# Hybrid trunk step on one core: the indexer's products issued for two heads at a time, in the two row halves of the array

### What does this kernel compute?

```python
def trunk_layer(x, pos, lw, past):
    h = rms_norm(x, norm1)
    proj = jnp.einsum('btd,de->bte', h, w_in)            # 2048 -> 7264 columns
    aq, ak, av, iq, ik, iw, bq, bk, bv, cz, cxbc, cdt = jnp.split(proj, SPLIT_OFFSETS, axis=-1)
    ...
    x = x + jnp.einsum('bte,ed->btd', mix, w_out)
    u = jax.nn.relu(jnp.einsum('btd,df->btf', rms_norm(x, norm2), w_up))
    x = x + jnp.einsum('btf,fd->btd', jnp.square(u), w_down)

def dsa_select_attend(q, qi, wi, k, v, ki, limit, topk):
    idx_logits = jnp.einsum('bqhd,bsd->bqhs', qi, ki).astype(jnp.float32) * IDX_DIM ** -0.5
    score = jnp.einsum('bqhs,bqh->bqs', jax.nn.relu(idx_logits), wi.astype(jnp.float32))
    score = jnp.where(admissible[None, None, :], score, -jnp.inf)
    _, sel = lax.top_k(score, topk)
    ...
```

### Which lines change?

Heads h and h + 1 are issued together, in the slot that was that of head h; the slot of h + 1 has no step of the indexer. The two products of 256 columns come first (rows 0 to 63 into one bank, rows 64 to 127 into the next), then the two of 128 columns. The sample's products alternate between the row halves in the same way, in the slot of the last pair of four. All steps that are dated from the last head come one slot earlier. The arithmetic, the number of products and their shapes stay the same; ScalarE and VectorE follow the same due slots, so they get two heads every second slot.

```diff
     for h in range(IDX_HEADS):
-        due["ip", h] = after(3) + 3 + h
+        due["ip", h] = after(3) + 3 + h // 2 * 2
...
-                for h in range(IDX_HEADS):
+                halves = (slice(0, 64), slice(64, 128))
+                for h in range(0, IDX_HEADS, 2):
                     yield due["ip", h]
...
-                    r = slice(64 * (h % 2), 64 * (h % 2) + 64)
-                    keys = SM if h % 2 == 0 else IKD
-                    q = IQ[r, h // 2, :]
-                    free_bank(pe, l, ("ip", h))
-                    apart(pe)
-                    out = mb(("ip", h))
-                    pe.matmul(out[:, 0:SEQ], q[:, P:SEQ], keys[r, 0:SEQ], start=True, stop=True)
-                    mm = pe.matmul(out[:, SEQ:SEQ + P], q[:, 0:P], keys[r, 0:P], start=True, stop=True)
-                    done_filling(mm, ("ip", h))
-                    if h % 4 != 3:
+                    q = IQ[:, h // 2, :]
+                    for odd in range(2):
+                        free_bank(pe, l, ("ip", h + odd))
+                        apart(pe)
+                    for odd, keys in enumerate((SM, IKD)):
+                        r = halves[odd]
+                        pe.matmul(mb(("ip", h + odd))[:, 0:SEQ], q[r, P:SEQ], keys[r, 0:SEQ], start=True, stop=True)
+                    for odd, keys in enumerate((SM, IKD)):
+                        r, key = halves[odd], ("ip", h + odd)
+                        done_filling(pe.matmul(mb(key)[:, SEQ:SEQ + P], q[r, 0:P], keys[r, 0:P], start=True, stop=True), key)
+                    if h % 4 != 2:
                         continue
...
-                        r = slice(64 * odd, 64 * odd + 64)
-                        keys = IKD if odd else SM
-                        for i in range(2):
-                            out = mb(key)[0:DEC_SEQ, 192 * i:192 * i + 192]
-                            q = IQ[r, h // 2 - 1 + i, SEQ:TOK]
-                            pe.matmul(out[:, 0:PAST], q, IKC[r, :], start=True, stop=True)
-                            mm = pe.matmul(out[:, PAST:192], q, keys[r, SEQ:TOK], start=True, stop=True)
-                        done_filling(mm, key)
+                    for i in range(2):
+                        q = IQ[:, h // 2 - 1 + i, SEQ:TOK]
+                        at = 192 * i
+                        for odd in range(2):
+                            r, key = halves[odd], ("is", h // 2 - 1 + odd)
+                            pe.matmul(mb(key)[0:DEC_SEQ, at:at + PAST], q[r], IKC[r, :], start=True, stop=True)
+                        for odd, keys in enumerate((SM, IKD)):
+                            r, key = halves[odd], ("is", h // 2 - 1 + odd)
+                            mm = pe.matmul(mb(key)[0:DEC_SEQ, at + PAST:at + 192], q[r], keys[r, SEQ:TOK], start=True, stop=True)
+                            if i:
+                                done_filling(mm, key)
```

More of the change, by code:

```diff
@@ L865, in mixers @@
+                    if h % 4 != 2:
                         continue
                     for odd in range(2):
-                        key = ("is", h // 2 - 1 + odd)
-                        free_bank(pe, l, key)
+                        free_bank(pe, l, ("is", h // 2 - 1 + odd))
                         apart(pe)
-                        r = slice(64 * odd, 64 * odd + 64)
-                        keys = IKD if odd else SM
-                        for i in range(2):
-                            out = mb(key)[0:DEC_SEQ, 192 * i:192 * i + 192]
-                            q = IQ[r, h // 2 - 1 + i, SEQ:TOK]
-                            pe.matmul(out[:, 0:PAST], q, IKC[r, :], start=True, stop=True)
-                            mm = pe.matmul(out[:, PAST:192], q, keys[r, SEQ:TOK], start=True, stop=True)
```

### What did one profiled run look like?

The page is one execution under the profiler, slowest core; times in us unless marked ns, Lnnn a source line. Parts: engine busy times, 40 slices in busy tenths (PEclk is TensorE's granted clock), DMA queues, the critical chain, the costliest instruction groups (busy, mean ns, idle before and its releaser), DMA issues.

```text
span 3140.2 us, 52610 instructions
## 1 busy us (share of the span) xinstructions
PE 3084.0 (98%) x20829; PEld 3037.7 (97%) x20829; DVE 1713.8 (55%) x2127; ACT 1156.1 (37%) x1381; POOL 136.9 (4%) x115
## 2 busy tenths in 40 slices
PE   5999999999999999999999999999999999999998
PEld 5999999999999999999999999999999999999998
DVE  4566577765444445444646747777644444444544
ACT  3334553343333333233433345433433333333333
POOL 4000000020000000000110000001100000000001
PEclk8999999999999999999999999999999999999998
DMA  5535443345444454454444444334444544544542
GB/s 172 172 115 158 132 141 94 111 145 150 151 147 149 151 147 147 150 150 147 151 144 141 145 138 132 118 97 139 147 149 148 151 150 147 149 152 147 149 151 88
DMA packets 233861, 444.41 MB, mean 142 GB/s; under 512 B 23072, under 2 KB 23520, under 8 KB 233424
## 3 DMA queue, kind: packets, MB, share of 16 engines
q1 hardware_dynamic: 228320, 426.37, 44.9%
q0 software_dynamic: 5424, 16.43, 1.6%
HBM read 430.94 MB, written 12.85 MB: 141 GB/s over the span
## 4 chain that ended last, share of the span: by engine, by line
PE 68%; issue 28%; DVE 1%; DMA 1%; DVEq 1%; POOLq 1%; ACT 0%; SPq 0%; ACTq 0%
PE G L691 21%; PE G L693 20%; PE G L692 20%; PE M L728 1%; PE M L915 1%; PE M L967 1%; PE M L861 1%; POOLq L536 1%; PE M L969 0%; DVEq L1383 0%; PE M L973 0%; PE M L805 0%; PE M L786 0%; DMA raw<-in_w_in 0%; DMA U<-in_x_prompt 0%
## 5 line engine op out<-in xcount | busy, mean ns | idle before, releaser
L1355 DVE TENSOR_TENSOR raw_parts<-raw,whi 128x1024 fp32r<-128x1024 f32 (+1 forms) x816 | 1015.8, 1260 | 838.5 <-ACT whi L1087 823.2
L1087 ACT ACTIVATE whi<-raw 128x1024 fp32r<-128x1024 f32 (+1 forms) x816 | 850.3, 1045 | 1409.4 <-PE G L693 1382.8
L691 PE MATMUL G<-X_parts,whi 128*128 128x320 f32 x3840 | 1202.0, 313 | 28.7 <-DVE raw_parts L1355 23.3
L693 PE MATMUL G<-X_parts,raw_parts 128*128 128x320 f32 x3840 | 1188.3, 309 | 0.0
L692 PE MATMUL G<-X_parts,whi 128*128 128x320 f32 x3840 | 1188.1, 309 | 0.0
L691 PE MATMUL G<-U_parts,whi 128*128 128x320 f32 x2560 | 794.0, 310 | 3.1 <-DVE raw_parts L1355 3.1
L693 PE MATMUL G<-U_parts,raw_parts 128*128 128x320 f32 x2560 | 792.0, 309 | 0.0
L692 PE MATMUL G<-U_parts,whi 128*128 128x320 f32 x2560 | 792.0, 309 | 0.0
L691 PEld LDWEIGHTS G<-X_parts,whi 128*128 128x128 f32 x3840 | 722.5, 188 | 35.2 <-issue 23.8
L692 PEld LDWEIGHTS G<-X_parts,whi 128*128 128x128 f32 x3840 | 722.8, 188 | 0.8
L693 PEld LDWEIGHTS G<-X_parts,raw_parts 128*128 128x128 f32 x3840 | 722.4, 188 | 0.0
(11 more groups left out here) (272 smaller groups left out, 1332.4 us busy)
## 6 DMA issues: line engine op xcount, KB each, us to landing
raw<-in_w_up SPq DMA_DIRECT2D x256, 512.0 KB, 3.7
raw<-in_w_down SPq DMA_DIRECT2D x256, 512.0 KB, 3.7
raw<-in_w_in SPq DMA_DIRECT2D x224, 512.0 KB, 3.6
raw<-in_w_out SPq DMA_DIRECT2D x64, 512.0 KB, 3.7
U<-in_x_prompt SPq DMA_DIRECT2D x2, 1024.0 KB, 7.7
out_y_prompt<-U SPq DMA_DIRECT2D x8, 256.0 KB, 2.3
bias_ext<-XC POOLq DMA_DIRECT2D x2, 768.0 KB, 4.5
raw<-in_w_in SPq DMA_DIRECT2D x16, 80.0 KB, 2.0
```

Of the source, the lines that this page charges most:

```text
L691: pe.matmul(out, hi, xh, start=(i == 0 and k == 0), stop=False)
L693: mm = pe.matmul(out, lo, xh, start=False, stop=(c == part[1] - 1 and k == KC - 1))
L1087: act.activation(whi[:, c % 4, :, cols], raw[:, c, :, cols], ACT.Copy).then_inc(high_done.sem, 1)
L1355: dve.tensor_tensor(wlo[:, c, :, cols], raw[:, c, :, cols], whi[:, c % 4, :, cols].bitcast(F32), ALU.subtract)\
```

### How long did it take before?

| what | value |
|---|---|
| median of three runs | 3141.83 us |
| span of the profiled execution | 3140.2 us |
| TensorE busy (matmuls) | 3084.0 us, 98% |
| VectorE busy | 1713.8 us, 55% |
| ScalarE busy | 1156.1 us, 37% |
| from 160 to 234 us: TensorE, VectorE, ScalarE busy | 74.00, 48.43, 27.26 us of 74.00 |
| the same stretch: granted clock, share of the DMA engines | 1.00, 0.39 |
| from 234 to 260 us: VectorE busy | 21.37 us of 26.00 |
| idle of TensorE before the products of L861 | 6.2 us over 32 times, ended by "issue" |
| idle of ScalarE before the relu of L1127 | 90.4 us over 32 times, ended by L862 |

### What happened to the run time?

The kernel now needs 0.73% less time.

The changed kernel takes 3118.16 us (median of four runs, 3112.6 to 3119.99) against 3141.0 us beside it: ratio 0.9927, 95% interval 0.9912 to 0.9941, which is 18.5 to 27.6 us less. The forecast was 3123.5 us, range 3118 to 3133, so the median lies 0.16 us inside the lower end.

What follows compares the result with a forecast made beforehand. TensorE was taken to bound the kernel where the change acts. Pairs saving 16.8 us and sample steps about 3 us sum to 19 to 20 us, less one or two for switches: 3123.5 us, range 3118 to 3133 us.

Steps and rivals of the forecast that it cites:

- TensorE bounds the stretch, so what a step saves comes off the end: Indexer stretch, 160 to 234 us: TensorE busy throughout at clock 1.00, so indexer savings shorten the kernel in full.
- The sample's blocks show that two halves cost as much as one: Old trace at 178.44 us: even and odd blocks meeting take 0.39 us together, one alone 0.38, so halves run together.
- A pair costs what a head costs and saves 1.05 us, 16 times: Indexer's 32 heads: a pair costs about one head's 1.05 us, so 16 pairs save 16.8 us.
- most of a head's time is streaming: Indexer step of one head, 1.05 us: mostly streaming (256 columns alone 0.70 us), the rest entry, exit and switch.
- The sample's steps save 0.3 to 0.4 us, eight times: Sample's products: four blocks at 1.19 us become two double blocks, 0.3 to 0.4 us less, eight times, about 3 us.
- No new wait from VectorE and ScalarE: Indexer stretch: two heads every second slot, relus waiting only for the pair before; no new wait expected.
- the feared way to no gain: Doubled steps meet VectorE finishing a projection; TensorE waits about 1 us per pair: 3141 us, or 3146 with bad overlap.
- The load of VectorE: Indexer stretch shrinks to about 65 us with 48.4 us of VectorE work in it, 75%.
- One or two microseconds off for switches that the halves don't hide: Deduction of one or two us from the summed saving of 19 to 20 us, for switches not hidden by two halves.

### Why was the prediction right?

**The main cause.** The indexer's products contract over 64 rows and fill half of the array. When the products of an even and an odd head stand next to each other in TensorE's queue, their passes start within 0.01 us of each other and run side by side, so a pair takes 1.05 us where two single heads took 2.10. With both heads put into the same row half (the odd head's products computed from the even head's data, in the same banks, slots and order as in the change), a pair took 1.70 us and the kernel 3135.58 us, 5.1 us less than the kernel before and not 22.9.

**TensorE bounds the stretch, so what a step saves comes off the end.** Right. At a granted clock of 1.00 the way from the indexer's first product to a fixed later transpose shrank from 300.2 to 290.1 us in layer one, about what eight pairs and four sample steps save there (8.4 and 1.5 us), and the rest of the program after layer two's transpose takes 1140.1 us in both kernels.

**The sample's blocks show that two halves cost as much as one.** Right, and this was the step that carried the forecast. One place of the old trace, 0.39 us for two blocks that met against 0.38 for one alone, foretold the new cost of the pair. The Trainium skill, "TensorEngine Tiling (Array Packing)", Key Properties, says that different tiles of the array can load weights and multiply in parallel. The trace agrees for the two row halves: 1.05 us for a pair, 1.70 us in one half.

**A pair costs what a head costs and saves 1.05 us, 16 times.** Right: 1.34 us from ordinary product to ordinary product, before for one head and after for two, so 16.8 us. The runs split it: 0.40 us per pair (6.4 us) is one entry and exit less, as with one row half (2.10 to 1.70); 0.65 us per pair (10.4 us) is the overlap. So the rival explanation, that saved entries make the gain, holds for 6.4 of the 16.8 us. The entry and the exit are seen in the changed kernel's starts. From the last ordinary product to the first half-array pass 0.24 us pass, and 0.25 us between the first two ordinary products behind the pair, where 0.15 is the rule; the first pass of 256 columns takes 0.32 us until the next and the second one 0.21; and the last pass of 128 columns takes 0.20 us until the ordinary product, the one before it 0.11. The four excesses make 0.39 us. The Trainium skill's "TensorEngine Tiling (Array Packing)", Key Properties, says that a change of the tiling mode drains the engine; a cost at each entry and exit fits that, though no run here parts the drain from the rest of that time. That most of a head's time is streaming was right (0.65 of 1.05 us), but the 0.70 us that the kernel before shows for the 256 columns is no measure of it: that row starts at 163.53 us, and the head's second product 0.53 us later.

```profile
164.06 0.38 PE L862 MATMUL M<-SS,U 64*128 64x128 f32 x2
```

**The sample's steps save 0.3 to 0.4 us, eight times.** Right: 1.20 to 0.82 us, 3.0 us. With the heads paired and the sample's order left alone the gain per layer was 8.5 us instead of 10.0.

**No new wait from VectorE and ScalarE.** Right. TensorE's waits for VectorE are the same as before (26.3 and 5.2 us against 26.4 and 5.5), so the feared way to no gain, late remainders in the doubled slots, did not come about; it would have needed 1.2 us of waiting per pair (19.8 us over 16). The load of VectorE was sized well: in the 64.1 us from 158.2 to 222.3 us of the changed kernel, which answer to 160 to 234 us before, VectorE is busy for 46.85 us, 73%, where 75% was forecast. The fuller stretch lies behind it: from 227.2 to 253 us VectorE is busy for 24.12 of 25.8 us, and TensorE still for all of them.

**One or two microseconds off for switches that the halves don't hide.** This was the term that missed. Nothing was left unhidden: the pairs and the sample steps measured save 16.8 and 3.0 us, 19.8 in all, and layers at a granted clock of 1.00 gave 9.9 to 10.1 us each, about 20 us, which puts the kernel at about 3121 us. I had subtracted down to 18.3.

**The remaining three microseconds.** The measured difference is 22.9 us (18.5 to 27.6), and the median of 3118.16 us lies only 0.16 us inside the range that was forecast; that it still lies inside is partly luck. The 20 us of the mechanism lie in the interval, so the difference beyond them is not clear of noise. In the profiled executions (22.0 us apart) what goes beyond it stands outside the changed code: 1.8 us in the start, before the first indexer product, and stretches in which the mean granted clock was 0.83 (20 us in the kernel before) or 0.91 and 0.96 (20 and 40 us in the changed one). A kernel with the same cost of a pair and the same way of 290.2 us in each layer, each head's two products issued together, had a median of 3124.65 us; in its profiled execution the granted clock was 0.88 for 50 us behind the indexer's stage in each layer, about 6 us each. In the same place the kernel before had 0.93 in layer one and 1.00 in layer two, the changed one 1.00 in both. So in the profiled executions the last 2 us are clock and start; that the medians' last 3 us are the same is not shown, and whether the change itself makes such a drop rarer the few runs don't settle.

### What carries over to other kernels?

Products that contract over 64 rows leave half of the array idle: put two that use different row halves next to each other, into two banks as here, and count the pair at the price of one alone, its entry and exit included (1.05 us here). Adjacency in the queue is what has to be bought, here with one changed line of the schedule (the time per pair fell from 2.10 to 1.06 us by that alone); interleaving the products by hand added nothing to a head's four passes, and 0.38 us per step to the sample's blocks, where each half has eight passes in a row. Look in the old trace for a place where the two halves already meet: it prices the change before anything is written.

### What did the runs show that I had not expected?

- The order in the program didn't matter within a pair.
- A step of half-array products that stands alone carries about 0.4 us of entry and exit beside its streaming: 1.05 us for one head, 1.70 for two in the same half, so 0.65 us for the work of a head.
- Two kernels with the same cost in every changed place (the change, and the one with each head's products together) differed by 6.5 us in the median, 3118.16 and 3124.65 us, with four runs each and intervals of the ratio that overlap (0.9912 to 0.9941, 0.993 to 0.9963): in the slower one's profile the mean granted clock was 0.88 for 50 us in each layer, in a stretch where the programs are the same. A few rows at a clock of 1.00 tell differences of this size better than the totals.
